# Q first, K, V and gate columns in one pass, and a rearranged prologue in an eight-core encoder step

## What was changed

K, V and the gate columns become one block kind `kv` of 1032 columns (four half-blocks of 256 rows, 2064 elements a partition), done in three matmuls of 344 columns into three banks per tile; Q is made before them. ScalarE evicts K and V of a tile in four copies. The gate sums and the last pair of K transposes move into the output projection of the group before. The statistics of the second pair of tiles for the up projection move behind the first exponentials. The output projection's products use other buffers (`pa`, `psu`), the rounding of V moves from VectorE to GpSimd, and eight more steps of dense work follow the first scores. In the prologue, the adaLN rows 2 to 4 become dense units of group 0's attention, roundings of weights are strewn in, and rows of x are loaded earlier for group 1.

```diff
-    half_blocks = [("k", 0), ("k", 1), ("v", 0), ("v", 1), ("q", 0), ("q", 1)]
+    half_blocks = [("q", 0), ("q", 1), ("kv", 0), ("kv", 1), ("kv", 2), ("kv", 3)]
...
     def dense_units(k):
         if k == 0:
-            return conv
+            return conv + [(0, "ada", v, i) for v in range(2, 5) for i in range(2)]
...
         toks.append(("S", 0, 0))
         toks.append(("S", 0, 1))
+        dense_to(lead + 8)
...
     def pe_qkv(e, G):
         k, W, nt, TW = G.i, G.W, G.nt, G.T
+        R.nw = 3
-        for tl in range(nt):
-            for c in range(8):
-                m = e.matmul(ps[0:TW, b, tl * NH:(tl + 1) * NH], lhsT=h1T[:, c, tl * 128:tl * 128 + TW], rhs=wflb[:, c, :], start=(c == 0), stop=(c == 7), skip_group_check=True)
-        m.then_inc(den.sem, den.mark((k, "fl")))
-        for kind in ("k", "v"):
...
+        for tl in range(nt):
+            bank = []
+            for j in range(3):
+                b, w = R.wide((k, "kv", tl, j))
+                if w:
+                    e.wait_ge(*w)
+                bank.append(b)
+            for c in range(8):
+                if tl == 0 and c % 2 == 0:
+                    ring_wait(e, (k, "kv", c // 2))
+                for j in range(3):
+                    m = e.matmul(ps[0:TW, bank[j], 0:344], lhsT=h1T[:, c, tl * 128:tl * 128 + TW], rhs=wtile((k, "kv", c // 2))[:, c % 2, j * 344:(j + 1) * 344], start=(c == 0), stop=(c == 7), skip_group_check=True)
+                    if c == 7:
+                        m.then_inc(den.sem, den.mark((k, "kv", tl, j)))
+        for pr in range(len(G.pairs) - 1):
+            pe_turn_k(e, G, pr)
+
+    def pe_qkv_end(e, G):
+
+        pe_cumulate(e, G)
+        pe_turn_k(e, G, len(G.pairs) - 1)
...
+    def pe_out(e, G, N):
...
                 m.then_inc(den.sem, den.mark((k, "o", n, tl)))
+                if N and n == 0 and tl == min(1, nt - 1):
+                    pe_qkv_end(e, N)
...
-        if k < LAST and n in (7, 12):
-            pr = 0 if n == 7 else 1
+        at = (9, 15) if k == 1 else (7, 12)
+        if k < LAST and n in at:
+            pr = at.index(n)
...
             if k == 0:
-                for v in range(2, 5):
-                    pe_ada(e, v)
+                for v in (3, 4):
+                    pe_mod(e, v)
...
     def act_qkv(e, G):
+        for tl in range(4):
+            if F and tl % 2 == 0:
+                act_final_stats(e, F, tl // 2)
+            if tl < nt:
+                b0, b1, b2 = [R.where[(k, "kv", tl, j)] for j in range(3)]
+                e.wait_ge(den.sem, den.at((k, "kv", tl, 2)))
+                e.copy(kst[0:TW, tl, 0:344], ps[0:TW, b0, 0:344]).then_inc(kvq.sem, kvq.mark((k, "k0", tl)))
+                R.emptied((k, "kv", tl, 0), kvq, (k, "k0", tl))
+                e.copy(kst[0:TW, tl, 344:512], ps[0:TW, b1, 0:168]).then_inc(kvq.sem, kvq.mark((k, "k", tl)))
+                e.copy(vst[0:TW, tl, 0:176], ps[0:TW, b1, 168:344]).then_inc(kvq.sem, kvq.mark((k, "v0", tl)))
+                R.emptied((k, "kv", tl, 1), kvq, (k, "v0", tl))
+                e.wait_ge(gate_v.sem, gate_v.at((k, "flx", tl)))
+                e.copy(vst[0:TW, tl, 176:512], ps[0:TW, b2, 0:336]).then_inc(kvq.sem, kvq.mark((k, "v", tl)))
+                R.emptied((k, "kv", tl, 2), kvq, (k, "v", tl))
...
+            if F and tl == 2:
+                act_y(e, F, (0, 1))
...
     def act_attend(e, G):
+                if k > 0 and (n, x) == (0, 1) and len(groups[k - 1].pairs) > 1:
+                    act_h2_stats(e, groups[k - 1], 1)
...
     def act_program(e):
             if k > 0:
-                act_h2_stats(e, groups[k - 1])
+                act_h2_stats(e, groups[k - 1], 0)
...
     def dve_qkv(e, G):
+        for tl in range(4):
+            if tl < nt:
+                e.wait_ge(den.sem, den.at((k, "kv", tl, 2)))
+                e.tensor_tensor(flx[0:TW, tl, :], ps[0:TW, R.where[(k, "kv", tl, 2)], 336:344], bfb[0:TW, :], ALU.add).then_inc(gate_v.sem, gate_v.mark((k, "flx", tl)))
+            for t in {0: (0, 1), 2: (2,)}.get(tl, ()):
+                if F and t < F.nt:
+                    dve_final(e, F, t)
+        for pr in range(len(G.pairs) - 1):
+            dve_turn_k(e, G, pr)
+        if F and F.nt > 3:
+            dve_final(e, F, 3)
...
     def pool_qkv(e, G):
             e.tensor_copy(kB[0:TW, tl, :], kst[0:TW, tl, :]).then_inc(kbp.sem, kbp.mark((k, tl)))
+            e.wait_ge(kvq.sem, kvq.at((k, "v", tl)))
+            e.tensor_copy(V[0:TW, G.j0 + tl, :], vst[0:TW, tl, :]).then_inc(vbw.sem, vbw.mark((k, tl)))
```

More of the change, by code:

```diff
@@ L164, in build_program @@
     V = Vr[:, :].bitcast(BF16).rearrange("p (j d) -> p j d", d=ATT)
-    stage = [Vr[:, 2048 + 2048 * i:4096 + 2048 * i] for i in range(3)]
-    ring = sb("ring", [128, NR, 2048], BF16)
+    stage = [Vr[:, 2048 + 2064 * i:4112 + 2064 * i] for i in range(3)]
+    ring = sb("ring", [128, NR, 2064], BF16)
     u1 = sb("u1", [128, 32 * 256])
@@ L617, in pe_qkv, with pe_turn_k, pe_cumulate @@
             m.then_inc(den.sem, den.mark((k, "q", p)))
-    def pe_out(e, G):
+        for tl in range(nt):
[14 more added lines that the diff above has]
+            pe_turn_k(e, G, pr)
+    def pe_turn_k(e, G, pr):
+        k, TW, tls = G.i, G.T, G.pairs[pr]
+        b, w = R.wide((k, "kt", pr))
+        if w:
+            e.wait_ge(*w)
+        e.wait_ge(kbp.sem, kbp.at((k, tls[-1])))
+        pb = ps[:, b, :].bitcast(BF16)
+        for i, tl in enumerate(tls):
+            for p in range(4):
+                m = e.transpose(pb[:, (i * 4 + p) * 128:(i * 4 + p) * 128 + TW], kB[0:TW, tl, p * 128:(p + 1) * 128], identB[0:TW, 0:TW])
+        m.then_inc(den.sem, den.mark((k, "kt", pr)))
+    def pe_qkv_end(e, G):
+        pe_cumulate(e, G)
+        pe_turn_k(e, G, len(G.pairs) - 1)
+    def pe_cumulate(e, G):
+        k, nt = G.i, G.nt
+        b, w = R.wide((k, "F"))
+        if w:
+            e.wait_ge(*w)
+        e.wait_ge(gate_v.sem, gate_v.at((k, "lf")))
+        e.matmul(ps[:, b, 0:nt * NH], lhsT=triF[:, :], rhs=lfst[:, 0:nt, :].rearrange("p t h -> p (t h)"), start=True, stop=True, skip_group_check=True)
+        e.matmul(ps[:, b, 64:64 + nt * NH], lhsT=onesF[:, :], rhs=lfst[:, 0:nt, :].rearrange("p t h -> p (t h)"), start=True, stop=True, skip_group_check=True).then_inc(den.sem, den.mark((k, "F")))
+    def pe_out(e, G, N):
         k, nt, TW = G.i, G.nt, G.T
@@ L821, in pe_ada_half @@
             for c in range(4):
-                m = e.matmul(ps[0:4, b, :], lhsT=sT[:, hf * 4 + c, :], rhs=stage[n % 3].rearrange("p (c n) -> p c n", n=512)[:, c, :], start=(hf == 0 and c == 0), stop=(hf == 1 and c == 3), skip_group_check=True)
+                m = e.matmul(ps[0:4, b, :], lhsT=sT[:, hf * 4 + c, :], rhs=stage[n % 3][:, 0:2048].rearrange("p (c n) -> p c n", n=512)[:, c, :], start=(hf == 0 and c == 0), stop=(hf == 1 and c == 3), skip_group_check=True)
                 if c == 3:
@@ L830, in pe_ada, with pe_mod @@
                 pass
[L831 to L838, removed]
+        pe_mod(e, v)
+    def pe_mod(e, v):
+        b, w = R.wide(("mod", v))
+        if w:
+            e.wait_ge(*w)
+        e.wait_ge(modr_w.sem, modr_w.at((v, 1)))
+        for c in range(8):
+            m = e.transpose(ps[:, b, c * 4:c * 4 + 4], modr[v % 2][:, c * 128:(c + 1) * 128], identF[0:4, 0:4])
+        m.then_inc(den.sem, den.mark(("mod", v)))
     def pe_program(e):
@@ L853, in pe_program @@
             if k > 0:
-                pe_out(e, groups[k - 1])
+                pe_out(e, groups[k - 1], G)
+            else:
+                pe_qkv_end(e, G)
             pe_attend(e, G)
@@ L882, in act_x_stats @@
     def act_x_stats(e, G, pr):
-        for i, tl in enumerate(G.pairs[pr]):
-            e.wait_ge(xin_in[i].sem, xin_in[i].at((G.i, tl)))
-        act_stats(e, G, 0, xin, G.pairs[pr], 2 * pr)
+        for tl in G.pairs[pr]:
+            t = xt(G, tl)[1]
+            e.wait_ge(t.sem, t.at((G.i, tl)))
+        act_stats(e, G, 0, lambda tl: xt(G, tl)[0], G.pairs[pr])
     def act_x_load(e, G, pr):
-        for i, tl in enumerate(G.pairs[pr]):
-            e.dma_start(out=xin[0:G.T, i, :], in_=src(G)[rows(G, tl), :]).then_inc(xin_in[i].sem, xin_in[i].mark((G.i, tl), 16))
+        for tl in G.pairs[pr]:
+            to, t = xt(G, tl)
+            e.dma_start(out=to[0:G.T, :], in_=src(G)[rows(G, tl), :]).then_inc(t.sem, t.mark((G.i, tl), 16))
     def act_h1(e, G, pr):
@@ L914, in act_qkv @@
             act_xq_load(e, H, G)
[L915 to L937, removed]
-            e.activation(facx[:, 0:PT + 1, :], facx[:, 0:PT + 1, :], AF.Exp).then_inc(fca.sem, fca.mark((k, "g")))
-        else:
-            if G.j0:
-                e.activation(facg[:, 0:G.j0, :], facx[:, 0:G.j0, :], AF.Exp).then_inc(fca.sem, fca.mark((k, "g")))
-                e.activation(comb[:, :, :], cma[:, :, :], AF.Exp).then_inc(fca.sem, fca.mark((k, "comb")))
-            e.activation(fin[:, :, :, :], fia[:, :, :, :], AF.Exp).then_inc(fca.sem, fca.mark((k, "in")))
         if F:
```

(70 more changed lines are left out.)

197 lines of the change are left out of this document (90 added, 107 removed).

## What the kernel has to compute

```python
D_MODEL = 1024; BATCH = 16; SEQ = 4096; DEC_BATCH = 8; DEC_SEQ = 16; PAST_LEN = 4096
N_ATT_HEADS = 8; HEAD_DIM = 64; CONV_DIM = 512; CONV_WIDTH = 3; D_FF = 4096
...
sh1, sc1, gt1, sh2, sc2, gt2 = jnp.split(jax.nn.silu(c) @ w_ada + b_ada, 6, axis=-1)
h = modulate(rmsnorm(x, g1), sh1, sc1)
p = h @ w_in                        # columns: q 512, k 512, v 512, fl 8, bg 512, cg 512, u 512
logf = jax.nn.log_sigmoid(fl + b_f)
F = jnp.cumsum(logf, axis=1)
s = q @ k.T * ATT_SCALE + Fq - Fk   # causal; the sample rows also see the cache
att = softmax(s) @ v
cv, conv_state = short_conv(cg * u, conv_prev, w_conv)
merged = jnp.concatenate([rmsnorm(att, g_att), rmsnorm(bg * cv, g_conv)], axis=-1)
x = x + gt1[:, None, :] * (merged @ w_out)
h = modulate(rmsnorm(x, g2), sh2, sc2)
x = x + gt2[:, None, :] * (jnp.square(jax.nn.relu(h @ w_up)) @ w_down)
y = modulate(rmsnorm(x, g_final), sh, sc)     # sh, sc from w_ada_final
# returned: y, k, v, logf and conv_state of the prompt and of the sample
```

## Baseline

| what | value |
|---|---|
| median of 3 runs | 4632.62 us (4631.22 to 5117.59) |
| the profiled execution's own time | 4630.66 us |
| span of its slowest core (core 1) | 4629.1 us |
| spans of all cores | 4571.4 to 4629.1 us |
| TensorE / VectorE / ScalarE / GpSimd busy | 3999.9 / 1853.9 / 1764.6 / 1532.9 us |
| TensorE busy, share of the span | 86% |
| TensorE busy in 160 to 200, 200 to 240, 240 to 280 us | 24.9, 23.2, 30.7 us of 40 |
| DMA busy in the same three stretches | 8%, 28%, 86% |
| TensorE busy in 400 to 4400 us, granted clock | 3571.0 us, 0.96 |
| longest wait of TensorE in 400 to 720 us, for VectorE's `xn` | 21.7 us |
| nine up or convolution matmuls within attention at full clock | 2.12 us |

### Its profile

The page is one execution under the profiler, slowest core; times in us unless marked ns, Lnnn a source line. Parts: engine busy times, 40 slices in busy tenths (PEclk is TensorE's granted clock), DMA queues, the critical chain, the costliest instruction groups (busy, mean ns, idle before and its releaser), DMA issues.

```text
span 4629.1 us, 71398 instructions; the slowest of 8 cores (4571.4 to 4629.1 us)
## 1 busy us (share of the span) xinstructions
PE 3999.9 (86%) x22583; PEld 1562.0 (34%) x22583; DVE 1853.9 (40%) x3100; ACT 1764.6 (38%) x2588; POOL 1532.9 (33%) x1787
## 2 busy tenths in 40 slices
PE   4588879989998989989697789898989899898978
PEld 1122333434342332423343334342423334242233
DVE  1424344443444343433344354544443444334332
ACT  2311333343535445365112323334343554545610
POOL 0125224242424334244232242424233342433522
PEclk8789989999999999999898889999999999999989
DMA  7387963627263451622856726262624435153253
GB/s 219 101 262 245 284 184 119 196 82 228 73 199 98 132 166 59 213 74 93 219 175 174 234 81 223 85 225 74 198 91 145 146 109 183 56 165 109 70 162 132
DMA packets 263408, 703.93 MB, mean 152 GB/s; under 512 B 48132, under 2 KB 78852, under 8 KB 262792
## 3 DMA queue, kind: packets, MB, share of 16 engines
q1 hardware_dynamic: 195536, 530.81, 37.0%
q10 hardware_dynamic: 63080, 149.66, 9.7%
q0 software_dynamic: 4432, 18.89, 1.8%
HBM read 614.95 MB, written 101.12 MB: 155 GB/s over the span
## 4 chain that ended last, share of the span: by engine, by line
PE 64%; DMA 9%; DVE 8%; ACT 7%; issue 6%; ACTq 2%; POOL 2%; SPq 1%; DVEq 0%; POOLq 0%
PE ps L558 24%; PE ps L794 15%; PE ps L647 6%; PE ps L664 5%; DMA yp<-xres 3%; PE ps L668 3%; ACT rr L875 3%; PE ps L784 2%; PE ps L822 2%; ACT u L1013 2%; POOL xres L1551 1%; DVE rr L1409 1%; DMA ring<-wb 1%; DVE u L1297 1%; PE ps L517 1%
## 5 line engine op out<-in xcount | busy, mean ns | idle before, releaser
L1013 ACT ACTIVATE u<-ps 128x1024 bf16<-128x1024 f32 (+3 forms) x1152 | 1034.6, 951 | 1033.9 <-PE ps L648 1033.3
L558 PE MATMUL ps<-u,ring 128*128 128x512 bf16 (+1 forms) x4352 | 1004.8, 374 | 118.8 <-DVE rr L1409 82.0
L794 PE MATMUL ps<-ring,u 128*128 128x512 bf16 (+1 forms) x3640 | 809.1, 381 | 7.1 <-DMA ring<-wb 5.5
L1566 POOL TENSOR_TENSOR u<-rr 128x512 bf16<-128x512 bf16 (+1 forms) x544 | 541.5, 999 | 736.9 <-DVE rr L1409 576.2
L1409 DVE TENSOR_SCALAR rr<-ps 128x512 bf16<-128x512 f32 (+1 forms) x544 | 356.0, 658 | 779.0 <-PE ps L558 759.4
L558 PEld LDWEIGHTS ps<-u,ring 128*128 128x128 bf16 x4352 | 375.9, 99 | 696.1 <-issue 337.5
L794 PEld LDWEIGHTS ps<-ring,u 128*128 128x128 bf16 (+1 forms) x3640 | 355.3, 98 | 438.8 <-issue 17.6
L558 PE MATMUL ps<-h1T,ring 128*128 128x512 bf16 (+1 forms) x1632 | 404.4, 393 | 61.2 <-DMA ring<-wb 26.3
L1551 POOL TENSOR_TENSOR xres<-xres,tb 128x512 f32<-128x512 f32 x130 | 160.7, 1267 | 877.7 <-DVE tb L1263 877.7
L647 PE MATMUL ps<-u,kT 64*128 64x512 bf16 (+3 forms) x1152 | 349.2, 380 | 85.8 <-ACT u L1013 85.0
L1263 DVE TENSOR_TENSOR tb<-ps,u 128x512 f32<-128x512 f32 (+1 forms) x260 | 179.5, 691 | 565.2 <-PE ps L794 337.2
(11 more groups left out here) (162 smaller groups left out, 3544.3 us busy)
## 6 DMA issues: line engine op xcount, KB each, us to landing
ring<-wb SPq DMA_DIRECT2D x768, 512.0 KB, 3.9
u<-xp ACTq DMA_DIRECT2D x128, 512.0 KB, 8.5
u<-rowsd SPq DMA_DIRECT2D x68, 512.0 KB, 8.3
yp<-xres ACTq DMA_DIRECT2D x64, 512.0 KB, 11.2
Vr<-w_ada SPq DMA_DIRECT2D x24, 1024.0 KB, 8.5
kp<-u ACTq DMA_DIRECT2D x64, 256.0 KB, 7.8
vp<-u ACTq DMA_DIRECT2D x64, 256.0 KB, 11.0
Vr<-w_up SPq DMA_DIRECT2D x16, 1024.0 KB, 10.1
```

The costliest lines, as they stand in the source:

```text
L558: m = e.matmul(ps[:, b, 0:W], lhsT=wtile(key)[:, c, (u[2] % 2) * 128:(u[2] % 2 + 1) * 128], rhs=src_T[:, c, 0:W], start=(c == 0), stop=(c ...
L794: m = e.matmul(ps[0:TW, tl, :], lhsT=aT[:, oc * 4 + f, tl * 128:tl * 128 + TW], rhs=wtile(key)[:, f, :], start=False, stop=(oc == 7 and f ...
L1013: e.activation(Pr[:, 2 * (n % 2) + x, :, c0:GW], ps[:, 2 * x:2 * x + 2, c0:GW], AF.Exp, scale=ATT_SCALE).then_inc(prb.sem, prb.mark((k, n, ...
L1566: e.tensor_tensor(aT[:, ff, 0:H.W], v, v, ALU.mult).then_inc(aTw.sem, aTw.mark((H.i, ff)))
```

## On the chip

The changed kernel takes 4649.69 us (median of 13 runs; lowest 4633.70), the kernel before 4643.38 us beside it (lowest 4618.14). That is slower by about 0.5%, some 21 us, where 117 us less had been forecast.

A forecast was written before the change was run, and what follows sets the result against it. TensorE, busy for 86% of the span, was taken to set the end. Steady groups: 23 + 21 + 45 + 20 - 50, about 60 us; then 4632 - 60 - 45 - 12 = 4515 us, range 4455 to 4580.

The forecast's parts named there:

- the charge for the joined stage: Joined K and V pass: ScalarE's four-piece evictions, VectorE's interleaved final norms and later products cost 3 us in 16 groups, 50 us.
- 23 us from the gate logits' matmuls and their gap: Steady groups: 520 gate-logit matmuls (15.5 us) and a 10.1 us gap go, K and V grow about 2 us; 23 us saved.
- 21 us from a Q that no longer waits behind V's evictions: Q projection in the steady groups: no longer waits behind the evictions of V, up to 21 us saved.
- 45 us of the 85 us idle before the scores: Before the scores: first exponentials behind two squares, not four, and eight more dense matmuls; 45 of 85 us idle back.
- 20 us of clock: TensorE after the gaps: less time at the lower clock, about 1.5 us in 14 groups, 20 us saved.
- 45 us from the adaLN products moved into group 0's attention: Prologue: adaLN products of rows 2 to 4 meet half-idle TensorE and idle DMA engines in group 0's attention; 45 us saved.
- 12 us in group 1's down projection: Second group's down projection: 12 of the 21.7 us wait there saved.
- strongest counter-case: Joined stage costs 8 us per group instead of 3, weight staging keeps prologue's gain, gap before scores returns: near 4690 us.

## Review

### Why the prediction was wrong

The forecast was 4515 us, 117 us less than before; the kernel came out 0.46% slower (1.0026 to 1.0067). Of the gains that it named, all but that of the clock came, but each only in part; the step that failed most is the charge for the joined stage.

**Main cause.** The change puts the final norms of the group two back between the tiles of the joined K and V pass, behind Q, and with them the stores of y: issued 23.9 and 29.2 us after the start of the stage instead of 15.6 and 21.5. The stores read `xres`, into which GpSimd must write the residual of the next group. A store of 512 KB landed 10.6 us (median) after its issue, the first one 33.5 us into the stage instead of 23.7, so GpSimd waited for it, VectorE for GpSimd's two product buffers, the PSUM banks for VectorE, and TensorE for the banks: the last residual addition ended at 47.6 us instead of 41.5. Shown by two kernels that differ only in where the four stores are issued, both with the norms early: 1.0073 of before with late stores, 0.9919 with early ones, 71 us. Up to 15 us of that come by another way, TensorE's wait for the gate sum (25.4 against 10.4 us), as ScalarE issues two of the late stores just ahead of the gate's exponential. The other way round, the kernel before with only these stores later took 1.0076. In the changed kernel the norms and stores put early brought it from 1.0046 to 0.9919, and the norms early with late stores brought nothing. The Trainium skill, "DMA: Bandwidth & Descriptors", section "Rules for kernel authors", advises, for the overlap of a DMA with compute, to issue it early and to wait on its semaphore late; these runs agree, with 71 us between the two places of issue.

**The charge of 3 us in each of 16 groups, 50 us, for the joined stage: the failed step.** It covered ScalarE's pieces, the final norms among them and VectorE's later products, and left out the store. TensorE's waits in the profiled cores: 44.4 us for the gate sum (8.0 before), 44.4 us for the products of the output projection (24.5 + 18.5 + 1.4; 12.8 before), 13.2 us for the K transposes (2.7 before), 10.3 us for the copy of u (1.1 before). Together they are 112 us where they had been 25, so 88 us more, and the slow clock after them comes on top: the output projection's 1040 matmuls took 247.9 us instead of 230.4. As an estimate from these figures, that is 105 us, or 6.6 us in each of 16 groups instead of 3. The output projection's stage of groups 2 to 15 grew from 186.5 to 242.0 us, of which about 12 us (0.88 us in 14 groups, from the timeline) are gate sums and K transposes moved there.

**23 us from the gate logits' matmuls and their gap, and 21 us from a Q that no longer waits behind V's evictions.** Mis-sized: the gate matmuls' 15.5 us and 10.1 us of idle time went, and K and V grew by 1.8 us (236.5 to 238.3). Q's idle time fell from 21.3 to 8.3 us only, and the first pair of K transposes now comes right behind the last K tile, so that the transposes' idle time went from 2.7 to 13.2. The stage of K, V and Q became 22 us shorter over 14 groups, and the 12 us of moved work are part of that.

**45 us of the 85 us idle before the scores, by ScalarE's squares split and eight more dense matmuls ahead.** Mis-sized, though the sum seems to bear it out (85.8 us became 34.4). It was counted for the steady groups, but 20.9 us of it were one wait in group 0, in which ScalarE waited for weights and rounded them. From 400 us on the wait fell from 62.2 to 34.4 us, so 28 us came. Alone in the kernel before, this part (the split statistics and the eight dense steps) gave 0.9921 (0.9886 to 0.9955), 36 us. In the changed kernel the waits above, some of them just ahead of the same scores, took more than that.

**20 us of clock, from 14 groups without a gap before the scores.** Not got. The median granted clock of the two dies was 0.940 and 0.942 before and 0.941 and 0.941 after. The gap before the scores was replaced by gaps before the gate sum and before the first dense matmuls, each with matmuls at the lower clock, 1.2 GHz, after it: sixteen took 6.45 us after a gap of 5.90, and 3.62 us where no gap stood before them.

**The prologue, 45 us from the adaLN products moved into group 0's attention, and 12 us in group 1's down projection.** 26 us came by the start of group 1 and 23 us were left at the start of group 2. Of the 26 us, 20.9 us are the wait in group 0 that went with the roundings of weights strewn into the attention, so that, as an estimate from these two, some 5 us are left for the moved products. The prediction took the DMA engines for idle, but the products bring their weights' loads with them: in 180 to 210 us the DMA engines were busy for 88% (14% before), and TensorE for 19.3 of 30 us. The products still waited for their weights, and the rows of x of the first pair are still loaded after the attention. The chain of waits of the changed kernel there:

```profile
180.84 16.59 DMA Vr<-w_ada
...
228.17 4.39 DMA u<-xp
232.65 1.16 ACT rr L905 x2
```

In group 1 the down projection gave 7.6 us of the 12 (86.8 to 79.2 us), but its first stage and output projection took 9.9 us more (24.5 + 13.6 to 30.8 + 17.2).

**The prediction's strongest counter-case,** 4690 us, had VectorE's longer chain hold the last K transposes and all eight products, 8 us in each group, and no gain left in the prologue or before the scores. Its direction was right for the steady groups, its cause half: VectorE waits for GpSimd, and GpSimd for a store. The two gains that it gave up came in part.

What stays open: how much of the remainder the joined pass costs by itself, and with it the gate sum, whose operand was made 25 us into the stage or later in every kernel with the joined pass and 2.4 us into it before. No run made it early. With norms and stores early the kernel is 0.8% faster than before, no more than the split statistics alone bring, though it also has a better prologue. Its 51.2 us wait for the output projection's weights is a candidate (all four K, V half-blocks are held until the last tile, and two of the projection's loads need their slots), but no run took that away.

### What to carry to other kernels

Before moving work of a helper engine, follow what it releases, through stores too: the next writer of a buffer waits for a store that reads it, some 10 us after the issue here. Price a reordering by the time at which the last event of each chain falls in the period (here the last residual addition, 41.5 to 47.6 us), not by adding up the waits it removes, and look where in the span a sum of waits stands before it is spread over all groups (20.9 of 85 us were one wait in group 0). TensorE started the output projection's last matmul at 38.5 us of the period before (24.9 + 13.6 in group 3), so the chain had little slack to give. A later place for a waiting instruction does not help when the engine it waits for does its next task only afterwards: with the gate sum two tiles later, its wait fell from 44.4 to 12.0 us and 49.9 us appeared behind it.

### What the runs showed of the hardware

GpSimd's rounding of V, which the change took from VectorE, has two durations. The tile view of the changed kernel (min/median/max ns):

```profile
L1591 POOL CAST Vr<-u x65: 608/1598/1607, 104.8 to 4201.6; 128x512 bf16<-128x512 f32 x64, 16x512 bf16<-16x512 f32 x1
```

The same rounding took VectorE 420 ns (median) in the kernel before. Two of them in one group, the first without a final norm of VectorE beside it, the second beside one:

```profile
1101.17 0.61 POOL L1591 CAST Vr<-u 128x512 bf16<-128x512 f32 x1 [1.81 <-ACT u L968]
...
1110.47 1.60 POOL L1591 CAST Vr<-u 128x512 bf16<-128x512 f32 x1
```

```profile
1108.78 1.27 DVE L1230 SCALAR_TENSOR_TENSOR xres<-xres,stat,u 128x1024 f32<-128x1024 f32 x1
1110.22 1.37 DVE L1233 TENSOR_TENSOR xres<-xres,u 128x1024 f32<-128x1024 f32 x1 [0.17 <-DVE xres L1230]
```

The Trainium skill, "SBUF — State Buffer", section "SBUF: two separate sides", says that a VectorE instruction with two SBUF inputs and a GpSimd instruction that reads SBUF lock each other out of a shared port pair for the whole instruction. The rows agree: 1.60 us beside such an instruction of VectorE, 0.61 us without. What it cost here no run shows; the additions waited for stores and products, not for the rounding.
